# Two groups of head pairs in an RWKV-7 stage: staggered by one segment of the inversion, or by half a tile

## Chip, cores, metric

One Trainium2 chip, 8 cores, one sequence of the batch per core, no exchange between cores. The metric is the device time in microseconds of the slowest core. Engines in the rows: PE is TensorE, DVE is VectorE, ACT is ScalarE, POOL is GpSimd, SP is SyncE, which issues the transfers.

## What is computed

A decoder block with two token mixers. The change lies in the first of them, the RWKV-7 mixer with its state recurrence over 4096 positions and 12 heads of 64:

```python
def rwkv7_mix(pr, pk, pv, pw, pa, pg, ...):
    wf = (w0 + jnp.tanh(pw) @ w2).astype(f32)
    decay = jnp.exp(-jnp.exp(-jax.nn.softplus(-wf) - 0.5))
    a = jax.nn.sigmoid((a0 + pa @ a2).astype(f32))
    gate = (jax.nn.sigmoid(pg) @ g2).astype(f32)
    kk = kk / jnp.maximum(jnp.linalg.norm(kk, axis=-1, keepdims=True), 1e-12)
    k = pk.astype(f32) * (1.0 + (a - 1.0) * k_a.astype(f32))
    ...
    def step(state, inp):                       # rwkv7_recurrence
        sa = -jnp.einsum('bhvk,bhk->bhv', state, kk_t)
        state = (state * w_t[:, :, None, :]
                 + sa[..., None] * (kk_t * a_t)[:, :, None, :]
                 + v_t[..., None] * k_t[:, :, None, :])
        y = jnp.einsum('bhvk,bhk->bhv', state, r_t)
    ...
    yn = ((y - mean) * lax.rsqrt(var + GN_EPS)) * lnx_w + lnx_b
    return ((yn + bonus) * gate) @ w_a
```

Ahead of it stand RMSNorm, modulation and the projection `w_in`; behind it dilated window attention, the gated merge and a SwiGLU feed-forward.

## The kernel before

The kernel is one program of five stages in series, with a barrier between them: projection (writes PT to HBM), `phaseB_rwkv`, attention, merge, feed-forward. Only `phaseB_rwkv` is touched.

It goes over 32 tiles of 128 positions. The 12 heads are six pairs (`hp` 0 to 5), each with buffers of its own: `Ft[hp]` (float32), `Ht[hp]` (bf16) and a state `Sbd[:, hp]`. `rkv_g`, `twl_g`, `al_g` and `sgl_g` hold the inputs of a group of two tiles, in two sets, loaded by `load_group` from PT; `ya_g` holds the outputs of a group and is stored at its end.

The work of a tile is a list `steps` of instructions as functions of `hp`, cut into 27 segments by `seg(kind)`. I count them from 0, by the line of their `seg` call:

- 0 (L953): decay, a and gate projections on TensorE, evicted by VectorE and ScalarE (sigmoid). 1 (L966): a sigmoid. 2 (L969): cumulative sums by a float32 matmul with TRI, exponentials on ScalarE. 3 (L978): square on ScalarE, sum over the head on TensorE (bones), logarithm on ScalarE.
- 4 and 5 (L985, L1008): elementwise products on VectorE and GpSimd. 6 (L1011): bonus sum. 7 (L1016): four transposes. 8 (L1023): score matrices, masked on VectorE.
- 9 (L1042): the level masks (`mlev`) for the triangular inverse. Per pair two 128x128 products on VectorE, two 128x896 products on GpSimd, and one addition of the identity on GpSimd.
- 10 to 21 (L1057 and L1063, kind "inv"): the inverse of a triangular matrix by six levels of doubling. Even segments: two 128x128 matmuls a pair (A) and a copy on ScalarE. Odd segments: an identity matmul of 512 columns and four of 128 (B), and an eviction, on VectorE at levels 1, 3 and 5 and on ScalarE at levels 2, 4 and 6. Each level needs the one before.
- 22, 23 (L1077, L1086): products with the inverse. 24 (L1097, kind "pm"): output and state update with `Sbd`. 25, 26 (L1123, L1132): group norm, bonus and gate, into `ya_g`.

The order is written out by hand. `P.op` appends an instruction to the stream of its engine and works out the semaphores to wait for; nothing is reordered later, so each engine does its instructions in the order in which they are emitted. `ps` segments are emitted pair by pair, `ew` and `pm` segments instruction by instruction for all six pairs. The PSUM bank of a product is taken by `B(hp, k)` from a counter that runs over all eight banks. Each run of `inv` segments is emitted for two groups, pairs 0 to 2 (G0) and 3 to 5 (G1), with G1 one segment behind. All other segments follow each other for six pairs. All instructions are issued by the lambda at L1153, so that all rows of the stage carry this line.

Of the kernel before, what the change touches and what calls it, by code (L numbers as in the profile page):

```python
# [829 lines left out]
def phaseB_rwkv(nc, P, sb, ps, psb, PT, YA, par, pcol, b_par, w2, a2, g2, w0row, tmasks, dbg=False):  # L830
    CDEC = math.exp(-0.5)
    NP = 6
    with ExitStack() as es:
# [84 lines left out]
        def tile_body(n):  # L918
            TPG = GT // 128
            gi, s2 = n // TPG, (n // TPG) % 2  # L920
            if n % TPG == 0 and gi + 1 < NG:
# [233 lines left out]
            def emit_seg_pair(si, hp):  # L1155
                curh[0] = {}
                for (eng, fn, rd, wr) in steps[bounds[si]:bounds[si + 1]]:
                    emit_one(eng, fn, rd, wr, hp)

            si = 0  # L1160
            nseg = len(bounds) - 1
            while si < nseg:
                kind = segkind.get(bounds[si], "ps")
                if kind == "ew":
                    for (eng, fn, rd, wr) in steps[bounds[si]:bounds[si + 1]]:
                        for hp in range(npr):
# [2 lines left out]
                    si += 1
                elif kind == "pm":  # L1170
                    dicts = [{} for _ in range(npr)]
                    for (eng, fn, rd, wr) in steps[bounds[si]:bounds[si + 1]]:
                        for hp in range(npr):
                            curh[0] = dicts[hp]
                            emit_one(eng, fn, rd, wr, hp)
                    si += 1
                elif kind == "inv" and npr == NP:
                    sj = si
                    while sj < nseg and segkind.get(bounds[sj], "ps") == "inv":
                        sj += 1  # L1180
                    ninv = sj - si
# [27 lines left out]
```

How the kernel before makes its waits and increments, by code:

```python
        def run(name, e):  # L145
            for waits, fn, semh, inc in P.streams[name]:
                for (s, v) in waits:
                    e.wait_ge(s, v)
                if fn is not None:
                    ins = fn(e)
                    ins.then_inc(semh, inc)
```

## Time and profile before

| | |
|---|---|
| Runs | 7684.5 us median of 2 (7649.8 and 7719.3) |
| The profiled execution | 7649.4 us, span of the slowest core 7647.9 us |
| Spans of the 8 cores | 7617.0 to 7647.9 us |
| Busy: PE, DVE, ACT, POOL | 4334.6, 3222.9, 2654.6, 2348.4 us |
| ACT_TABLE_LOAD in the RWKV stage | 63 of 1283 ns |
| Mean granted TensorE clock, slowest core | 0.735 |

The profile is of one execution, on its slowest core. Busy times are sums of the instructions' durations. PEclk is the granted TensorE clock, 1.00 being the upper level of 2.4 GHz and 0.50 the lower of 1.2 GHz. In the rows, `ps` is PSUM, `x12` twelve instructions that were merged into a row, and the brackets hold the idle time before a row and what ended it.

### The profile page before, as it was taken

What the parts mean: (1) busy time and instruction counts of PE and PEld (TensorE: products, weight loads), DVE (VectorE), ACT (ScalarE), POOL (GpSimd) and SP (SyncE); (2) the same over time, 40 slices, a digit from 0 to 9 for tenths busy, and PEclk for the clock granted to TensorE, in tenths of its full rate; (3) what the DMA queues carried; (4) which work ended last, traced back from release to release, by engine and by line L of the source; (5) the groups of instructions that cost most, each with busy time, mean ns of one, the idle gap of its engine ahead of it and who ended that gap; (6) DMA issues with size and microseconds to landing.
All of it is one profiled execution on the core that took longest, in us unless ns stands there. A gap on an engine that the chain in (4) does not pass through costs nothing.

```text
span 7647.9 us, 110199 instructions; the slowest of 8 cores (7617.0 to 7647.9 us)
## 1 busy us (share of the span) xinstructions
PE 4334.6 (57%) x30904; PEld 2868.5 (38%) x30904; DVE 3222.9 (42%) x6094; ACT 2654.6 (35%) x7007; POOL 2348.4 (31%) x3040
## 2 busy tenths in 40 slices
PE   8178689355455545554555455333336517767776
PEld 8033234233333333333333333211112216656665
DVE  0443410466555655565556655434333302222222
ACT  0434123344455445444544455322201102222222
POOL 0001420445544554455445544200023330000000
PEclk9689999676667666666766676555567758888888
DMA  4222122100000000000000000101043250000000
GB/s 137 83 83 100 61 94 105 36 10 10 10 10 6 6 10 10 10 10 10 10 8 3 10 10 3 36 34 38 2 143 116 99 193 23 23 31 26 23 23 23
DMA packets 185100, 320.54 MB, mean 42 GB/s; under 512 B 5696, under 2 KB 117440, under 8 KB 174912
## 3 DMA queue, kind: packets, MB, share of 16 engines
q1 hardware_dynamic: 184512, 313.49, 12.1%
q8 instruction: 272, 4.46, 0.2%
q14 instruction: 316, 2.59, 0.1%
HBM read 214.90 MB, written 98.57 MB: 41 GB/s over the span
## 4 chain that ended last, share of the span: by engine, by line
PE 51%; DVE 13%; ACT 12%; POOL 10%; issue 10%; DMA 4%; ACTq 0%; DVEq 0%; POOLq 0%; SPq 0%
PE ps L1153 19%; PE ps L414 9%; POOL Ht L1153 5%; PE ps L795 4%; PE ps L799 4%; DVE Ht L1153 4%; PE ps L808 4%; ACT Ft L1153 3%; PE ps L235 2%; ACT Ht L1153 2%; ACT pT L600 2%; DVE Ft L1153 2%; DVE pT L604 2%; PE ps L720 2%; POOL Ft L1153 1%
## 5 line engine op out<-in xcount | busy, mean ns | idle before, releaser
L1153 PE MATMUL ps<-Ht 128*128 128x128 bf16 (+2 forms) x10368 | 1124.6, 248 | 706.0 <-DVE Ht L1153 646.5
L1153 ACT ACTIVATE Ht<-ps 128x256 bf16<-128x256 f32 (+3 forms) x2304 | 839.4, 481 | 1456.5 <-PE ps L1153 1436.9
L1153 PEld LDWEIGHTS ps<-Ht 128*128 128x128 bf16 (+1 forms) x10368 | 796.0, 109 | 1081.3 <-issue 897.4
L414 PE MATMUL ps<-hT,wbf 128*128 128x512 bf16 x3456 | 773.9, 383 | 104.8 <-POOL wbf L393 93.0
L1153 POOL TENSOR_TENSOR Ht<-Ht,mlev 128x896 bf16<-128x896 bf16 x384 | 705.0, 1874 | 225.9 <-DVE Ht L1153 191.7
L1153 POOL TENSOR_TENSOR Ft<-Ft 128x128 f32<-128x128 f32 x576 | 243.8, 448 | 1144.4 <-PE ps L1153 770.4
L1153 DVE TENSOR_TENSOR Ht<-Ht,mlev 128x128 bf16<-128x128 bf16 x384 | 578.4, 1576 | 0.0
L414 PEld LDWEIGHTS ps<-hT,wbf 128*128 128x128 bf16 x3456 | 338.7, 98 | 511.1 <-issue 123.3
L795 PE MATMUL ps<-h,wfi 128*128 128x256 bf16 x2816 | 392.1, 286 | 213.9 <-ACT h L788 213.9
L1153 ACT ACTIVATE Ft<-ps 128x128 f32<-128x128 f32 (+1 forms) x1536 | 391.5, 303 | 350.6 <-PE ps L1153 308.8
L1153 DVE CAST Ht<-ps 128x512 bf16<-128x512 f32 x576 | 376.3, 688 | 277.2 <-PE ps L1153 270.8
L824 POOL TENSOR_TENSOR x1f<-tmpF,x1f 128x256 f32<-128x256 f32 x128 | 94.7, 740 | 1278.3 <-DVE tmpF L821 1269.2
L1153 PE MATMUL ps<-Ht,identB 128*128 128x512 bf16 x1152 | 469.2, 407 | 0.0
L1153 PE MATMUL ps<-Ht,bones 128*128 128x128 bf16 x384 | 99.6, 261 | 633.7 <-DVE Ht L1153 438.8
L1153 POOL TENSOR_TENSOR Ht<-Ft 128x128 bf16<-128x128 f32 x768 | 358.1, 502 | 143.1 <-DVE Ft L1153 143.1
L795 PEld LDWEIGHTS ps<-h,wfi 128*128 128x128 bf16 x2816 | 286.0, 102 | 264.6 <-issue 221.1
L799 PE MATMUL ps<-h,wfi 128*128 128x256 bf16 x2816 | 384.2, 282 | 0.0
L803 DVE TENSOR_TENSOR actT<-ps,su 128x256 bf16<-128x256 f32 x352 | 149.5, 425 | 533.9 <-PE ps L795 512.7
L1153 DVE SCALAR_TENSOR_TENSOR Ft<-rkv_g,par,Ft 128x128 f32<-128x128 bf16 x192 | 73.0, 446 | 600.6 <-ACT Ft L1153 600.5
L1153 PE MATMUL ps<-TRI,Ft 128*128 128x256 f32 x384 | 160.0, 601 | 280.6 <-ACT Ft L1153 280.6
L808 PE MATMUL ps<-actT,wfo 128*128 128x256 bf16 x2816 | 310.0, 273 | 10.9 <-DVE actT L803 10.9
L1153 PEld LDWEIGHTS ps<-Ht,bones 128*128 128x128 bf16 x384 | 39.7, 103 | 702.2 <-issue 702.0
(196 smaller groups left out, 7620.2 us busy)
## 6 DMA issues: line engine op xcount, KB each, us to landing
PT<-stg SPq DMA_DIRECT2D x54, 1024.0 KB, 3.9
wstg<-w_in SPq DMA_DIRECT2D x13, 2048.0 KB, 10.3
wa_t<-w_ada SPq DMA_DIRECT2D x8, 3072.0 KB, 13.9
stgF<-w_ffn_in SPq DMA_DIRECT2D x40, 512.0 KB, 4.9
rkv_g<-PT SPq DMA_DIRECT2D x16, 1152.0 KB, 6.7
qkv<-PT SPq DMA_DIRECT2D x18, 1024.0 KB, 9.9
xt<-xT SPq DMA_DIRECT2D x8, 2048.0 KB, 7.5
x_t<-xT SPq DMA_DIRECT2D x8, 2048.0 KB, 15.5
```

What stands on the lines that cost most here:

```text
L235: P.op("pe", lambda e, t=t, j=j, kc=kc, jj=jj: e.matmul(ps[6][:, jj:jj + 1], lhsT=t[:, kc, j * 128:(j + 1) * 128], rhs=sc[:, kc:kc + 1], s ...
L414: P.op("pe", lambda e, pi=pi, s=s, kc=kc, tsl=tsl: e.matmul(ps[pi][:], lhsT=wbf[s][:, kc, :], rhs=hT[:, kc, tsl], start=(kc == 0), stop=(k ...
L600: P.op("act", lambda e, bank=bank, slot=slot, h=h: e.activation(out=pT[slot][:, h, :], in_=ps[bank][:, 0:256], func=AF.Exp, scale=0.125), ...
L604: P.op("dve", lambda e, slot=slot, h=h: e.tensor_tensor(out=pT[slot][:, h, :], in0=pT[slot][:, h, :], in1=maskT[:], op=ALU.mult), reads=[b ...
L720: P.op("pe", lambda e, po=po, kc=kc, js=js: e.matmul(ps[po][:], lhsT=wo[:, kc, js], rhs=merged[:, kc, :], start=(kc == 0), stop=(kc == 7)) ...
L795: P.op("pe", lambda e, pu=pu, kc=kc, hc=hc: e.matmul(ps[pu][:, 0:T2], lhsT=wfi[:, kc, hc * 128:(hc + 1) * 128], rhs=h2[:, kc, :], start=(k ...
L799: P.op("pe", lambda e, pg=pg, kc=kc, hc=hc: e.matmul(ps[pg][:, 0:T2], lhsT=wfi[:, kc, DFF + hc * 128:DFF + (hc + 1) * 128], rhs=h2[:, kc, ...
L803: P.op("dve", lambda e, pg=pg, si=si, hc=hc: e.tensor_tensor(out=actT[:, hc, :], in0=ps[pg][:, 0:T2], in1=su[si][:], op=ALU.mult), reads=[ ...
L808: P.op("pe", lambda e, pf=pf, hc=hc, jc=jc: e.matmul(ps[pf][:, 0:T2], lhsT=wfo[:, hc, jc * 128:(jc + 1) * 128], rhs=actT[:, hc, :], start= ...
L824: P.op("pool", lambda e, jc=jc, tb=tb, xt=xt, s2=s2: e.tensor_tensor(out=xt[:, jc, :], in0=tb[:], in1=xt[:, jc, :], op=ALU.add), reads=[bt ...
L1153: P.op(eng, lambda e, c=rec: getattr(e, c.name)(*c.args, **c.kwargs), reads=rd(hp), writes=wr(hp))
```

## The change

The 27 segments stay as they are; what is changed is the order in which they are emitted. `tile_body` no longer emits but returns `pre`, `post`, `nseg` and `emit_seg(si, pairs)`. One loop over all segments of all tiles emits segment i for G0 and then segment i - LAG for G1, with LAG = 27 // 2 = 13, over tile boundaries. The stagger by one segment inside the inversion is gone. `pre` (the load of the next group) and `post` (the store) go with G1. The cut diff:

```diff
-            if n % TPG == 0 and gi + 1 < NG:
-                load_group(gi + 1)
+            def pre():
+                if n % TPG == 0 and gi + 1 < NG:
+                    load_group(gi + 1)
...
-                elif kind == "inv" and npr == NP:
...
-                    g0, g1 = (0, 1, 2), (3, 4, 5)
-                    for t in range(ninv + 1):
-                        for j in range(3):
-                            if t < ninv:
-                                emit_seg_pair(si + t, g0[j])
-                            if t >= 1:
-                                emit_seg_pair(si + t - 1, g1[j])
-                    si = sj
                 else:
-                    for hp in range(npr):
-                        emit_seg_pair(si, hp)
-                    si += 1
+                    for hp in pairs:
+                        curh[0] = {}
+                        for (eng, fn, rd, wr) in ops:
+                            emit_one(eng, fn, rd, wr, hp)
...
+        nseg0 = get_desc(0)["nseg"]
+        LAG = nseg0 // 2
+        total = NTL * nseg0
+        G0, G1 = (0, 1, 2), (3, 4, 5)
+        for i in range(total + LAG):
+            if i < total:
+                n, si = divmod(i, nseg0)
+                dsc = get_desc(n)
+                dsc["emit_seg"](si, G0)
+            j = i - LAG
+            if j >= 0:
+                n, si = divmod(j, nseg0)
+                dsc = get_desc(n)
+                if si == 0:
+                    dsc["pre"]()
+                dsc["emit_seg"](si, G1)
+                if si == nseg0 - 1:
+                    dsc["post"]()
```

ScalarE, from the state update of one tile to the next tile's sigmoid (segments 24 to 1), before. `gneps` marks segment 26, `ps,par` the first sigmoid of segment 0:

```order
L1153 ACTIVATE Ft<-ps 128x128 x18
L1153 ACTIVATE Ft<-Ft,gneps 128x128 x6
L1153 ACTIVATE Ft<-Ft 128x128 x6
L1153 ACTIVATE Ft<-Ft,par 128x128 x6
L1153 ACTIVATE Ft<-ps,par 128x128
```

The same stretch of ScalarE now, for one group. `Ht<-ps 128x256` is the copy of an A segment of the other group's inversion, `Ht<-ps 128x512` an eviction of its B segment:

```order
L1155 ACTIVATE Ht<-ps 128x256 x3
L1155 ACTIVATE Ft<-ps 128x128 x9
L1155 ACTIVATE Ht<-ps 128x256 x3
L1155 ACTIVATE Ft<-Ft,gneps 128x128 x3
L1155 ACTIVATE Ft<-Ft 128x128 x3
L1155 ACTIVATE Ft<-Ft,par 128x128 x3
L1155 ACTIVATE Ht<-ps 128x512 x3
L1155 ACTIVATE Ft<-ps,par 128x128
```

Each step of the inversion's evictions stands between two segments of the other group, and each segment appears once for each group in a tile.

TensorE, from segment 24 to the next tile's segment 0, before; the inversion stands ahead of it, as one run for six pairs:

```order
L1153 MATMUL ps<-Sbd,Ht 128x128 x6
L1153 MATMUL ps<-Ht,Sbd 128x128 x6
L1153 MATMUL ps<-Ht 64x128 x24
L1153 MATMUL ps<-Ht 128x128 x12
L1153 MATMUL ps<-Ft,bonesF 128x256 x6
L1153 MATMUL ps<-lw,twl_g 128x128
```

And now. The first row is segment 10 (A of level 1) of one group, which reads the level masks; `Sbd` is segment 24 of the other; `identB` with 512 columns is B of level 1 of the first, and `bonesF` segment 25 of the other:

```order
L1155 MATMUL ps<-Ht 128x128 x6
L1155 MATMUL ps<-Sbd,Ht 128x128 x3
L1155 MATMUL ps<-Ht,Sbd 128x128 x3
L1155 MATMUL ps<-Ht 64x128 x12
L1155 MATMUL ps<-Ht 128x128 x6
L1155 MATMUL ps<-Ht,identB 128x512
L1155 MATMUL ps<-Ht 128x128 x4
L1155 MATMUL ps<-Ht,identB 128x512
L1155 MATMUL ps<-Ht 128x128 x4
L1155 MATMUL ps<-Ht,identB 128x512
L1155 MATMUL ps<-Ht 128x128 x4
L1155 MATMUL ps<-Ft,bonesF 128x256 x3
```

The state update of one group has moved between two segments of the other group's inversion, behind the matmuls that read the other group's level masks.

## Rows read from the trace of the kernel before

**Rows 1.** Windows over the run: range, length, busy us (instructions), TensorE clock, DMA.

```profile
1390.00:4878.00 3488.00, 1805.43 (x14396) 1235.44 (x14395) 2034.52 (x4224) 1661.62 (x5247) 1785.09 (x2490) 0.68 0.03 8
4878.00:7648.00 2770.00, 1541.20 (x12120) 1117.74 (x12120) 807.85 (x1418) 613.84 (x1217) 374.32 (x357) 0.72 0.17 57
```

**Rows 2.** Windows of one tile by stretch, same columns.

```profile
2899.90:2920.30 20.40, 10.41 (x68) 7.78 (x67) 7.62 (x30) 14.14 (x52) 10.29 (x24) 0.67 0.02 7
2920.30:2934.00 13.70, 6.61 (x18) 4.38 (x18) 0.00 (x0) 9.58 (x33) 5.72 (x12) 0.62 0.42 117
2934.00:2947.00 13.00, 0.01 (x1) 0.04 (x1) 12.94 (x32) 0.52 (x3) 11.21 (x24) 0.50 0.00 1
2947.00:2952.60 5.60, 5.56 (x42) 3.88 (x42) 3.08 (x13) 3.04 (x6) 0.00 (x0) 0.54 0.02 3
...
2959.00:2978.50 19.50, 0.74 (x4) 0.27 (x4) 19.50 (x19) 0.77 (x2) 19.50 (x13) 0.50 0.00 1
2978.50:3001.40 22.90, 22.50 (x242) 16.60 (x243) 12.71 (x19) 17.80 (x48) 3.14 (x3) 0.90 0.01 2
...
sum 108.60, PE 56.08 PEld 38.66 DVE 62.84 ACT 52.02 POOL 55.90; mean PE 7.01 PEld 4.83 DVE 7.85 ACT 6.50 POOL 6.99
```

**Rows 3.** Waits of that tile: engine <- releaser: us, times, longest.

```profile
PE ps L1153 <- DVE Ht L1153: 34.4, 8, 17.4
```

**Rows 4.** Timeline of TensorE in that tile: start us, us, instruction, [idle before].

```profile
2898.91 1.01 PE L1153 MATMUL ps<-Ht,Sbd 128*128 128x128 bf16 x6
2899.85 3.74 PE L1153 MATMUL ps<-Ht 128*64 128x128 bf16 x36
2904.60 4.42 PE L1153 MATMUL ps<-Ft,bonesF 128*128 128x256 f32 x12 [1.00 <-ACT Ft L1153]
...
2920.26 5.11 PE L1153 MATMUL ps<-TRI,Ft 128*128 128x256 f32 x12 [8.99 <-ACT Ft L1153]
...
2979.84 0.63 PE L1153 MATMUL ps<-Ht,identB 128*128 128x512 bf16 x1
...
2980.94 0.64 PE L1153 MATMUL ps<-Ht,identB 128*128 128x512 bf16 x1
...
2983.12 0.38 PE L1153 MATMUL ps<-Ht,identB 128*128 128x512 bf16 x1
...
2983.67 0.38 PE L1153 MATMUL ps<-Ht,identB 128*128 128x512 bf16 x1
```

**Rows 5.** Windows of 3 us in the tile, columns as in Rows 1.

```profile
2980.00:2983.00 3.00, 3.00 (x22) 2.05 (x20) 1.97 (x3) 1.42 (x4) 1.64 (x2) 0.51 0.00 0
```

**Rows 6.** Timeline of ScalarE in that tile.

```profile
2909.28 1.85 ACT L1153 ACTIVATE Ft<-Ft,gneps 128x128 f32<-128x128 f32 x6
...
2912.23 2.40 ACT L1153 ACTIVATE Ft<-Ft,par 128x128 f32<-128x128 f32 x6
2914.65 1.28 ACT L1153 ACT_TABLE_LOAD   x1
2915.95 0.37 ACT L1153 ACTIVATE Ft<-ps,par 128x128 f32<-128x128 f32 x1
...
2919.71 1.29 ACT L1153 ACTIVATE Ft<-Ft 128x128 f32<-128x128 f32 x6
...
2922.83 3.97 ACT L1153 ACTIVATE Ft<-ps 128x256 f32<-128x256 f32 x12
2926.69 0.39 ACT L1153 ACTIVATE Ht<-rkv_g,par 128x128 bf16<-128x128 bf16 x1
...
2927.72 0.39 ACT L1153 ACTIVATE Ht<-rkv_g,par 128x128 bf16<-128x128 bf16 x1
...
2984.81 6.28 ACT L1153 ACTIVATE Ht<-ps 128x512 bf16<-128x512 f32 x17 [0.49 <-PE ps L1153]
```

**Rows 7.** Page, costliest groups: busy, mean ns, idle before.

```profile
L1153 DVE CAST Ht<-ps 128x512 bf16<-128x512 f32 x576 | 376.3, 688 | 277.2 <-PE ps L1153 270.8
```

**Rows 8.** Timeline of GpSimd in that tile.

```profile
2952.96 22.03 POOL L1153 TENSOR_TENSOR Ht<-Ht,mlev 128x896 bf16<-128x896 bf16 x12 [7.13 <-DVE Ht L1153]
2974.95 6.68 POOL L1153 TENSOR_TENSOR Ht<-Ht,ident 128x512 bf16<-128x512 bf16 x6
```

More of the change, by code:

```diff
@@ L1153, in emit_one, with emit_seg @@
                 P.op(eng, lambda e, c=rec: getattr(e, c.name)(*c.args, **c.kwargs), reads=rd(hp), writes=wr(hp))
[L1155 to L1162, printed above, removed]
+            def emit_seg(si, pairs):
                 kind = segkind.get(bounds[si], "ps")
+                ops = steps[bounds[si]:bounds[si + 1]]
@@ L1164, in tile_body @@
                 if kind == "ew":
[L1165 to L1166 removed]
+                    for (eng, fn, rd, wr) in ops:
+                        for hp in pairs:
                             curh[0] = {}
                             emit_one(eng, fn, rd, wr, hp)
[L1169 removed]
                 elif kind == "pm":
[L1171 to L1173 removed]
+                    dicts = {hp: {} for hp in pairs}
@@ L1174, in tile_body @@
+                    for (eng, fn, rd, wr) in ops:
+                        for hp in pairs:
                             curh[0] = dicts[hp]
                             emit_one(eng, fn, rd, wr, hp)
-                    si += 1
-                elif kind == "inv" and npr == NP:
[L1178 to L1181, printed above, removed]
-                    g0, g1 = (0, 1, 2), (3, 4, 5)
-                    for t in range(ninv + 1):
-                        for j in range(3):
-                            if t < ninv:
-                                emit_seg_pair(si + t, g0[j])
-                            if t >= 1:
-                                emit_seg_pair(si + t - 1, g1[j])
-                    si = sj
-                else:
-                    for hp in range(npr):
-                        emit_seg_pair(si, hp)
-                    si += 1
@@ L1206, in phaseB_rwkv, with post @@
-        for n in range(int(os.environ.get('KNT', S // 128))):
-            tile_body(n)
+                else:
+                    for hp in pairs:
+                        curh[0] = {}
+                        for (eng, fn, rd, wr) in ops:
+                            emit_one(eng, fn, rd, wr, hp)
+            def post():
+                if n % TPG == TPG - 1:
+                    P.dma("sp", YAv[:, :, gi * GT:(gi + 1) * GT], ya_g[s2][:], b_ya[s2], reads=[b_ya[s2]])
+                if dbg and n == NTL - 1:
+                    P.barrier()
+                    DBGF = nc.dram_tensor("DBGF", [128, NF, 128], F32, kind="ExternalOutput").ap()
+                    DBGH = nc.dram_tensor("DBGH", [128, NH, 128], BF16, kind="ExternalOutput").ap()
+                    DBGS = nc.dram_tensor("DBGS", [128, NP, 128], BF16, kind="ExternalOutput").ap()
+                    bd = P.buf("dbgd")
+                    P.dma("sp", DBGF[:, :, :], Ft[0][:], bd)
+                    P.dma("sp", DBGH[:, :, :], Ht[0][:], bd)
+                    P.dma("sp", DBGS[:, :, :], Sbd[:], bd)
```

22 lines of the change are left out of this document (10 added, 12 removed).

## The prediction

> **What bounds the kernel now.** I read the windows over the whole run first. The RWKV stage, the only one that the change touches, takes 1390 to 4878 us, 3488 of the 7648 us of the span, and in it no engine is busy for more than 2034.5 us (VectorE), with TensorE at 1805.4, ScalarE at 1661.6 and GpSimd at 1785.1 [rows 1]. No engine is the bound there, so waits are. The windows of one tile come next [rows 2]. The tile takes 108.6 us, and 32 such tiles make 3475 us. In each stretch something else is the limit. While the level masks are made (2959.0 to 2978.5), VectorE and GpSimd are busy all the time and TensorE for 0.74 us of 19.5. In the inversion (2978.5 to 3001.4), TensorE is busy for 22.5 of 22.9 us. The elementwise stretch at 2934.0 belongs to VectorE and GpSimd, and those at 2899.9 and 2920.3 are mostly ScalarE's. The waits of the same tile agree: TensorE's longest single wait for VectorE is 17.4 us, behind the masks [rows 3]. So the tile is a chain of stretches in series: 22.9 us of inversion with six pairs, and 85.7 us of all else.
>
> **What the change does.** It removes no arithmetic. It takes away the stagger of the two groups inside the inversion (G1 one segment behind G0), and it puts G1 thirteen segments, half a tile, behind G0. While one group, X, inverts (segments 10 to 21), the other, Y, does segments 24 to 26 and 0 to 8, segment by segment in turn. The promise is plain: Y's VectorE work beside X's TensorE work. What decides it is that each engine takes its instructions in the order written. A segment of the inversion for three pairs is short, and its next step on TensorE needs an eviction that stands on ScalarE or VectorE behind a whole segment of Y. The next segment of Y stands behind X's in turn.
>
> **The sum.** I walk one half tile, from X's first inversion matmul to the same point with the groups exchanged, at the lower TensorE clock (granted 0.50, the 1.2 GHz level). Waiting for an engine's queue is counted where it falls. Terms for X, the inversion with three pairs:
> - Level 1, matmuls A: the pairs come free one identity addition apart, about 1.1 us each [rows 8]. 2.3 us.
> - Matmuls B, one pair: from 2979.84 to 2980.94 is A plus B, 1.10 us, 0.87 of it B; three pairs 2.6 us [rows 4]. They are bare on the path at levels 1, 3, 4 and 6. Level 2's are hidden behind Y's ScalarE work and level 5's behind Y's VectorE work.
> - Level 2: three copies on ScalarE at 0.37 (17 in 6.28 us [rows 6]) and 0.5 us before the first, 1.6 us, and its eviction behind segment 26, 1.4 us.
> - Level 3: the first copy and B, 3.1. Level 4: copies 1.1, B and the last eviction 3.4.
> - Level 5: three casts on VectorE, 0.688 us each [rows 7], pitch a little less, 1.9 us. Then level 6: its first copy, 0.5 us, and B, 2.6.
> - Sum for X: 2.3 + 2.6 + 1.6 + 1.4 + 3.1 + 1.1 + 3.4 + 2.4 + 2.6 = 20.5 us.
>
> Terms for Y, halves of what six pairs take now, with what doesn't halve added:
> - Segment 24, the state update: half of 3.74 and of the 1.01 us ahead of it, with 0.5 for the wait on VectorE's sum between them, 2.9. Segment 25: half of 4.42, 2.2 [rows 4].
> - Segment 26: from its first ScalarE instruction at 2909.28 to the table load at 2914.65 is 5.4 us for six; half is 2.7, and 0.4 for the VectorE product that no longer hides: 3.1 [rows 6].
> - Segment 0: a table load of 1.28, and three pairs of (2919.71 - 2915.95) / 6 = 0.63: 3.2 [rows 6].
> - Segment 2: 1.2 us to the first result, a table load of 1.3, and half of 3.97: 4.5 [rows 4, 6].
> - Segment 3: ScalarE square, TensorE, ScalarE log, in turn, 1.03 to 1.07 us a pair (2926.69 to 2927.72): 2.7 before TensorE is free for X [rows 6].
> - Segments 4 and 5: half of the 13.0 us at 2934.0 is 6.5; with the exp ahead and the r_k product behind, 7.4 [rows 2].
> - Segments 7 and 8 up to the first level mask: half of the 5.6 us at 2947.0, 2.9 [rows 2].
> - Level masks: six at 22.03 / 12 = 1.84 us and one identity addition, 1.15 us, with 0.2 to TensorE: 12.4 [rows 8]. Nothing covers them. X is past its inversion by then, and X's segment 24 stands on TensorE behind Y's segment 10, which waits for them.
> - Sum for Y: 2.9 + 2.2 + 3.1 + 3.2 + 4.5 + 2.7 + 7.4 + 2.9 + 12.4 = 41.3 us.
>
> Together 61.8 us a half tile at the lower clock. Y's 41.3, doubled, is 82.6 a tile, next to the 85.7 us that the same work takes now. X's 20.5, doubled, is 41, where the inversion now costs 22.9. With six pairs, two groups hide each other's evictions, and TensorE warms up and runs at 1.00. With three pairs each level waits for its own evictions and for Y's queue. ScalarE also switches its function table four times a tile instead of two (now one load at 2914.65 and one ahead of 2922.83 [rows 6]), which is in the terms of segments 0 and 2.
>
> **The clock** is the term that I can only bound. At the lower level A plus B of a pair is 1.10 us. At the upper level it is 0.55 us (2983.12 to 2983.67) [rows 4]. If TensorE had the upper level from Y's segment 0 on, B at level 3 would be 1.3 us shorter with 0.4 at segment 2, level 4's 1.2, segment 7's 0.6, level 6's 1.3 and an eviction's 0.4: 5.2 us off, 56.6 a half. The first 8 us come out of a 12 us pause, as the inversion does now, where the clock is still 0.51 in 2980 to 2983 [rows 5], so nothing is saved there. TensorE is less continuous than in today's inversion, with pauses of 3 to 5 us behind segments 0, 3 and 4. I take a third of the saving: 60.0 us a half.
>
> **Ends.** Between the 64 starts of an inversion lie 63 halves, 3780 us. Ahead of them G0 does segments 0 to 9 alone, about 35 us by the terms above, and the first half lacks Y's segments 24 to 26, -8. At the end G1 does segments 10 to 26 alone, about 35. That is 3842 us, against 3488. Plus 354 us on the profiled execution's 7649.4 us gives 8003; I say 8005. The median of the runs of before, 7684.5, is 35 us above that execution, which is their scatter (7649.8 to 7719.3), and the other stages stay as they are.
>
> **Transfers.** Group loads are now issued when G1 enters the group, half a tile later than G0, and so one and a half tiles, over 160 us, ahead of G0's first use. They take some 20 us of a tile at most now (DMA busy 0.42 of the 13.7 us at 2920.3 [rows 2]). They cost nothing, nor does the later store; if a load were late, it would be once in two tiles.
>
> **A rule against a row.** ScalarE's table load takes 1.28 us, and the activation after it starts at 2915.95, 0.02 us behind it, on an engine that had worked until 2914.63 [rows 6]. Half tiles have two such loads, and the sum has them at 1.3 us each. If each cost another 1.4 us around it, a half would be 62.8 us and the run 8003 + 63 x 2.8 = 8179 us. The Trainium skill (ScalarE: Activation LUTs, section What ACT_TABLE_LOAD costs) gives about 1283 ns for the load and about 1380 ns for a drain, 2.66 us a switch. The row shows the first and not the second, so I give that case little.
>
> **Rivals.**
> - *The overlap works.* If Y's work covered the inversion but for half of X's 20.5 us, a half would be 41.3 + 10.3 - 1.7 (the clock) = 49.9, the stage 62 + 63 x 49.9 = 3206 and the run 7367 us. For it speaks that no engine is over 60% busy in the stage [rows 1] and that X and Y want different engines. Against it is the order: copies of X stand behind Y's exps and logs. It becomes faster by 2% (153 us) where a half falls under 52 us. Chance 0.15.
> - *The upper clock holds.* 56.6 us a half: 62 + 63 x 56.6 = 3628, 140 above now, 7790. Half of these cases would be within 2%. Chance 0.17.
> - *Table switches cost double,* 8179 us, 0.04.
> - *More waits than I see* (VectorE and GpSimd holding each other up between groups, banks of PSUM coming back late), 2 us or more a half: above 8130. Chance 0.06.
> - My own case, 57.5 to 62 us a half: 7847 to 8130, 0.58.
>
> Slower by 2% needs a half over 56.8 us. So slower 0.58 + 0.04 + 0.06 + half of 0.17, less a little for errors of the walk, 0.73; within 2%, about what a measurement of this kernel can tell from no change, 0.12; faster 0.15. The range, 7640 to 8170 us, leaves out the faster rival and the worst ends. The likeliest case alone is 7847 to 8130.
>
> **What would show it.** A steady tile near 120 us, with the group of masks and identity additions as the longest pause of TensorE, twice a tile and 11 to 12 us each. Table loads in the stage near 127 instead of 63. Granted clock in the stage between 0.55 and 0.75. TensorE's waits for ScalarE up. VectorE's and GpSimd's busy time per tile about as now. I am wrong if a half tile is under 55 us: then X's levels lie beside Y's segments after all. If the half is right but masks are not bare, other terms are too small.

## The result, and the profile after

The changed kernel takes 8125.0 us (median of 11 runs, 8032.4 to 8371.2) against 7717.8 us of the kernel before (10 runs, 7645.6 to 7928.1). The ratio is 1.050, with a 95% interval of 1.044 to 1.056: slower. Set on the 7649.4 us of the profiled execution that the prediction's sum was made against, the ratio gives 8033 us; the span of the profiled execution of the changed kernel is 8063.9 us. The two medians lie above these figures because of runs in which the cores of one die got a lower TensorE clock; the ratios leave such runs out, and of the kernel with LAG = 6 below only one run of six is left by that rule.

The page of the changed kernel, its span, the busy times and two of the costliest groups:

```profile
span 8063.9 us, 108250 instructions; the slowest of 8 cores (8013.0 to 8063.9 us)
...
PE 4620.7 (57%) x30617; PEld 3014.0 (37%) x30904; DVE 3120.2 (39%) x6094; ACT 2803.3 (35%) x7071; POOL 2344.3 (29%) x3040
...
L1155 PE MATMUL ps<-Ht 128*128 128x128 bf16 (+2 forms) x10368 | 1364.8, 271 | 1176.8 <-POOL Ht L1155 592.8
...
L1155 DVE CAST Ht<-ps 128x512 bf16<-128x512 f32 x576 | 373.1, 683 | 423.3 <-ACT Ft L1155 378.6
```

The stage in one window (columns as in Rows 1), and ScalarE's table loads in it:

```profile
1419.00:5295.00 3876.00, 2067.68 (x14202) 1373.52 (x14393) 1933.00 (x4223) 1809.04 (x5311) 1781.85 (x2493) 0.67 0.03 7
```

```profile
L1155 ACT ACT_TABLE_LOAD x127 | 162.9, 1283 | 148.3 <-PE ps L1155 147.2
```

Next to [rows 1] the stage takes 3876 us instead of 3488. VectorE is busy for 1933.0 us instead of 2034.5 and GpSimd for 1781.9 instead of 1785.1: no engine has more to do but TensorE (2067.7 us after 1805.4, at a clock of 0.67 after 0.68) and ScalarE (1809.0 after 1661.6). TensorE's instructions are the same ones. The mean of the `ps<-Ht` matmuls goes up from 248 to 271 ns, since more of the inversion's run at the lower clock. ScalarE has 127 table loads after 63. VectorE's casts had 277.2 us of idle time ahead of them [rows 7] and now have 423.3.

I measure the stage in what follows on one core, core 7 in every run, by the state updates on VectorE, which stand in each tile once for each pair: from the first of tile 0 to the last of tile 31, 31 tiles, or 31.5 where G1 runs half a tile behind. Before and after (median, then first and last start in us):

```profile
L1153 DVE SCALAR_TENSOR_TENSOR Sbd<-Sbd,Ft,ps x384: 264/280/315, 1485.8 to 4875.1; 64x64 bf16<-64x64 bf16 x192
```

```profile
L1155 DVE SCALAR_TENSOR_TENSOR Sbd<-Sbd,Ft,ps x384: 264/280/295, 1476.6 to 5251.1; 64x64 bf16<-64x64 bf16 x192
```

3389.3 / 31 = 109.3 us a tile before, and 3774.5 / 31.5 = 119.8 us after. The second is a mean that takes in the short ends of the stage, where one group works alone. A steady tile is read from the level masks of G1 in tile 0 and in tile 31 on the same core:

```profile
1457.53 11.04 POOL L1155 TENSOR_TENSOR Ht<-Ht,mlev 128x896 bf16<-128x896 bf16 x6 [8.89 <-DVE Ht L1155]
...
5203.16 11.04 POOL L1155 TENSOR_TENSOR Ht<-Ht,mlev 128x896 bf16<-128x896 bf16 x6 [7.96 <-DVE Ht L1155]
```

3745.6 / 31 = 120.8 us.

A half tile on the slowest core, from the first level mask of one group on GpSimd to that of the other:

```profile
2944.11 11.04 POOL L1155 TENSOR_TENSOR Ht<-Ht,mlev 128x896 bf16<-128x896 bf16 x6 [7.97 <-DVE Ht L1155]
...
3004.61 11.05 POOL L1155 TENSOR_TENSOR Ht<-Ht,mlev 128x896 bf16<-128x896 bf16 x6 [8.60 <-DVE Ht L1155]
```

60.5 us; single halves of the stage lie between 58.8 and 61.5 us, but for the first, of 52.6. Its waits:

```profile
ACT Ht L1155 <- PE ps L1155: 21.7, 12, 8.2
...
PE ps L1155 <- ACT Ht L1155: 11.5, 11, 3.4
PE ps L1155 <- POOL Ht L1155: 9.9, 3, 8.5
```

The longest single wait of TensorE, 17.4 us in [rows 3], is now 8.5 us, but it comes twice a tile, and eleven waits of TensorE for ScalarE's evictions stand beside it, 11.5 us in all. In the kernel before such waits made 7.1 us, eight of them, in a whole tile.

### The profile page after: what moved, and what is told of

Read it like the earlier page. It is cut to its first block, busy times and chain, and to the rows that moved or that the text cites. A ratio compares the mean times of both kernels' runs of the same rounds, so it can differ in the third digit from the quotient of the medians.

```text
span 8063.9 us, 108250 instructions; the slowest of 8 cores (8013.0 to 8063.9 us)
## 1 busy us (share of the span) xinstructions
PE 4620.7 (57%) x30617; PEld 3014.0 (37%) x30904; DVE 3120.2 (39%) x6094; ACT 2803.3 (35%) x7071; POOL 2344.3 (29%) x3040
## 3 DMA queue, kind: packets, MB, share of 16 engines
q1 hardware_dynamic: 184512, 313.49, 11.6%
## 4 chain that ended last, share of the span: by engine, by line
PE 48%; DVE 19%; ACT 13%; issue 11%; POOL 5%; DMA 3%; DVEq 0%; ACTq 0%; POOLq 0%; SPq 0%
PE ps L1155 17%; DVE Ht L1155 11%; PE ps L414 9%; PE ps L795 4%; PE ps L799 4%; PE ps L808 4%; ACT Ht L1155 3%; ACT Ft L1155 3%; PE ps L235 2%; POOL Ht L1155 2%; ACT L1155 2%; DVE Ft L1155 2%; ACT pT L600 2%; DVE pT L604 2%; PE ps L720 2%
## 5 line engine op out<-in xcount | busy, mean ns | idle before, releaser
L1155 PE MATMUL ps<-Ht 128*128 128x128 bf16 (+2 forms) x10368 | 1364.8, 271 | 1176.8 <-POOL Ht L1155 592.8
L1155 PEld LDWEIGHTS ps<-Ht 128*128 128x128 bf16 (+2 forms) x10368 | 922.7, 121 | 1713.5 <-issue 1573.1
L1155 ACT ACTIVATE Ht<-ps 128x256 bf16<-128x256 f32 (+3 forms) x2304 | 916.6, 437 | 1408.1 <-PE ps L1155 1378.0
L414 PE MATMUL ps<-hT,wbf 128*128 128x512 bf16 x3387 | 800.2, 394 | 111.7 <-POOL wbf L393 93.6
L1155 DVE CAST Ht<-ps 128x512 bf16<-128x512 f32 x576 | 373.1, 683 | 423.3 <-ACT Ft L1155 378.6
L1155 PE MATMUL ps<-Ht,identB 128*128 128x512 bf16 x960 | 511.9, 533 | 0.0
L1155 DVE TENSOR_TENSOR Ht<-Ht,mlev 128x128 bf16<-128x128 bf16 x384 | 495.2, 1353 | 0.0
L795 PEld LDWEIGHTS ps<-h,wfi 128*128 128x128 bf16 x2816 | 285.6, 102 | 265.1 <-issue 221.3
L1155 DVE TENSOR_TENSOR Ht<-ps,mask 128x512 bf16<-128x512 f32 x384 | 261.2, 680 | 256.4 <-PE ps L1155 256.4
L799 PEld LDWEIGHTS ps<-h,wfi 128*128 128x128 bf16 x2816 | 285.4, 101 | 43.2
```

The source lines that it names most:

```text
L414: P.op("pe", lambda e, pi=pi, s=s, kc=kc, tsl=tsl: e.matmul(ps[pi][:], lhsT=wbf[s][:, kc, :], rhs=hT[:, kc, tsl], start=(kc == 0), stop=(k ...
L795: P.op("pe", lambda e, pu=pu, kc=kc, hc=hc: e.matmul(ps[pu][:, 0:T2], lhsT=wfi[:, kc, hc * 128:(hc + 1) * 128], rhs=h2[:, kc, :], start=(k ...
L799: P.op("pe", lambda e, pg=pg, kc=kc, hc=hc: e.matmul(ps[pg][:, 0:T2], lhsT=wfi[:, kc, DFF + hc * 128:DFF + (hc + 1) * 128], rhs=h2[:, kc, ...
L1155: P.op(eng, lambda e, c=rec: getattr(e, c.name)(*c.args, **c.kwargs), reads=rd(hp), writes=wr(hp))
```

## The walk beside the trace

The rows at which a term of the walk ends, on TensorE, ScalarE and VectorE, from X's first inversion matmul at 2956.90 to Y's at 3017.41:

```profile
2956.90 0.37 PE L1155 MATMUL ps<-Ht 128*128 128x128 bf16 x2 [8.52 <-POOL Ht L1155]
...
2959.18 0.53 PE L1155 MATMUL ps<-Sbd,Ht 128*128 128x128 bf16 x3
...
2963.95 0.63 PE L1155 MATMUL ps<-Ht,identB 128*128 128x512 bf16 x1
...
2964.80 1.84 PE L1155 MATMUL ps<-Ft,bonesF 128*128 128x256 f32 x6
2966.48 0.50 PE L1155 MATMUL ps<-Ht 128*128 128x128 bf16 x6
...
2977.91 2.11 PE L1155 MATMUL ps<-TRI,Ft 128*128 128x256 f32 x6
...
2985.95 0.63 PE L1155 MATMUL ps<-Ht,identB 128*128 128x512 bf16 x1
...
2999.05 0.31 PE L1155 MATMUL ps<-identB,Ht 128*128 128x128 bf16 x1
...
3000.33 0.63 PE L1155 MATMUL ps<-Ht,identB 128*128 128x512 bf16 x1
...
3017.41 0.37 PE L1155 MATMUL ps<-Ht 128*128 128x128 bf16 x2 [7.91 <-POOL Ht L1155]
```

```profile
2967.71 1.00 ACT L1155 ACTIVATE Ft<-Ft,gneps 128x128 f32<-128x128 f32 x3
...
2970.56 1.54 ACT L1155 ACTIVATE Ht<-ps 128x512 bf16<-128x512 f32 x3
2972.12 1.28 ACT L1155 ACT_TABLE_LOAD   x1
...
2975.30 0.93 ACT L1155 ACTIVATE Ht<-ps 128x256 bf16<-128x256 f32 x3
...
2982.39 0.93 ACT L1155 ACTIVATE Ht<-ps 128x256 bf16<-128x256 f32 x3
2983.18 0.42 ACT L1155 ACTIVATE Ht<-rkv_g,par 128x128 bf16<-128x128 bf16 x1
...
2989.31 0.70 ACT L1155 ACTIVATE Ft<-Ft 128x128 f32<-128x128 f32 x3
```

```profile
2996.87 1.87 DVE L1155 CAST Ht<-ps 128x512 bf16<-128x512 f32 x3
```

| Term | Predicted | Measured | From, to |
|---|---|---|---|
| X: release of three pairs | 2.3 | 2.3 | 2956.90, 2959.18 |
| Y: segment 24 | 2.9 | 3.1 | to 2962.24 (three B, 0.855 each, ahead of 2964.80) |
| X: B, level 1 | 2.6 | 2.6 | to 2964.80 |
| Y: segment 25 | 2.2 | 1.7 | to 2966.48 |
| X: copies, level 2 | 1.6 | 1.2 | to 2967.71 |
| Y: segment 26 | 3.1 | 2.9 | to 2970.56 |
| X: evictions, level 2 | 1.4 | 1.6 | to 2972.12 |
| Y: table load, segment 0 | 3.2 | 3.2 | to 2975.30 |
| X: copy and B, level 3 | 3.1 | 2.6 | to 2977.91 |
| Y: segment 2 with its load | 4.5 | 4.5 | to 2982.39 |
| X: copies, level 4 | 1.1 | 0.8 | to 2983.18 |
| Y: segment 3 | 2.7 | 2.8 | to 2985.95 |
| X: B and eviction, level 4 | 3.4 | 3.4 | to 2989.31 |
| Y: segments 4 and 5 | 7.4 | 7.6 | to 2996.87 |
| X: casts, level 5, and a copy | 2.4 | 2.2 | to 2999.05 |
| Y: segments 7 and 8 | 2.9 | 3.0 | 2999.05 to 3000.33, and 3002.90 to 3004.61 |
| X: B, level 6 | 2.6 | 2.6 | 3000.33, and 2.57 on |
| Y: level masks | 12.4 | 12.8 | 3004.61 to 3017.41 |
| Sum | 61.8 (60.0 with the clock) | 60.5 | |

(3002.90 is 3000.33 and three B of 0.857 us.) Y's terms are 41.4 us measured for 41.3, X's 19.1 for 20.5. The B matmuls at levels 1, 3, 4 and 6 take 0.855 us a pair with an identity matmul of 0.63 us, the time of the lower clock. The granted clock was up elsewhere, as at 2965 to 2971, and down at 2974 to 2977 for level 3:

```profile
2965.00:2971.00 6.00, 4.59 (x37) 3.07 (x36) 3.68 (x12) 4.72 (x16) 3.42 (x9) 0.96 0.00 0
2974.00:2977.00 3.00, 1.17 (x9) 0.93 (x10) 0.48 (x1) 2.64 (x11) 0.00 (x0) 0.50 0.00 0
```

What follows: the chain that the prediction followed through the queues is the chain of the changed kernel. It does not yet follow that the lag is what costs the time. That needed experiments.

## Experiments

**The lag taken back, all else as changed.** The edit:

```diff
-        LAG = nseg0 // 2
+        LAG = 0
```

> The changed kernel with LAG = 0: the same loop and the same emission in groups of three pairs, but both groups in the same segment of the same tile, so the inversions stand beside each other again. Theory (each group's inversion is bare on the path, twice a tile, because of the lag): back to the time of the kernel before, ratio to it 0.99 to 1.01, a tile of about 108 us. Rival 1 (the cost lies in the new loop or in emitting three pairs at a time): stays near 1.05. Rival 2 (the stagger by one segment was needed inside the inversion): 1.01 to 1.03.

Ratio 1.042 (1.030 to 1.053), not 1.00. The state updates of its trace:

```profile
L1155 DVE SCALAR_TENSOR_TENSOR Sbd<-Sbd,Ft,ps x384: 264/280/296, 1485.4 to 5195.4; 64x64 bf16<-64x64 bf16 x192
```

3710.0 / 31 = 119.7 us a tile, 10.4 more than in the kernel before; a steady tile with the lag of thirteen is 120.8. Over the stage the lag adds 64 us (3774.5 for 3710.0), 0.8% of the run, which is also the step from 1.042 to 1.050: about 1 us a tile (35 us), and 29 us at the ends, where one group works alone. So rival 1 and rival 2 were right together, and my theory in that form was not: most of the loss stands without any lag. It comes with the loop, which emits every segment by threes and has no stagger. The trace of a tile shows where. From the first level mask to the first identity matmul, and the inversion (windows, columns as in Rows 1), and TensorE's first inversion segment:

```profile
2944.80:2974.60 29.80, 6.05 (x37) 2.63 (x35) 18.81 (x34) 1.92 (x5) 28.73 (x18) 0.55 0.00 1
2974.60:3001.20 26.60, 23.64 (x254) 16.77 (x252) 11.41 (x18) 18.07 (x49) 0.00 (x0) 0.92 0.01 2
```

```profile
2960.11 0.37 PE L1155 MATMUL ps<-Ht 128*128 128x128 bf16 x2 [0.70 <-DVE Ht L1155]
2972.21 0.37 PE L1155 MATMUL ps<-Ht 128*128 128x128 bf16 x2 [11.73 <-POOL Ht L1155]
```

The pairs of G0 are free at 2960.11, but TensorE's next instruction is segment 10 of G1, and its masks come behind those of G0 and G0's identity additions. So TensorE stands for 11.7 us. The two stretches are 29.8 and 26.6 us, and 25.8 and 23.2 us in the kernel before.

**A lag between.**

```diff
-        LAG = nseg0 // 2
+        LAG = 6
```

> The changed kernel with LAG = 6: the last levels of one group's inversion lie beside the first levels of the other's, the rest alone. Theory: about half of each inversion is bare, and one group's level masks lie behind levels of the other's inversion only as far as its queue lets them, so between the two kernels, ratio 1.01 to 1.05. Rival (any lag gives the same overlap of engines and what costs is contention between groups): 1.05, or above. If masks were hidden behind the other group's inversion, it would be under 1.00.

```profile
L1155 DVE SCALAR_TENSOR_TENSOR Sbd<-Sbd,Ft,ps x384: 264/280/295, 1485.6 to 5090.4; 64x64 bf16<-64x64 bf16 x192
```

3604.8 / 31.2 = 115.5 us a tile. Its profiled execution took 7872.1 us, 1.029 times the 7649.4 us before, the lowest of six runs (7872.1 to 8197.2); for this kernel there is no ratio with an interval. It is inside the 1.01 to 1.05 expected, and it shows that the lag is not neutral everywhere. With six segments, part of the inversions overlap, and so do part of one group's masks with the other's levels. Which of these gives the 4 to 5 us was not tried.

**Half of the inversion left out, in both kernels.** In levels 4 to 6 each segment keeps one matmul of one column:

```diff
             for lvl in range(1, 7):
                 seg("inv")
+                if lvl > 3:
+                    for k in (2, 3):
+                        if k == 3:
+                            seg("inv")
+                        add("pe", lambda hp, k=k: (lambda e: e.matmul(ps[B(hp, k)][:, 0:1], lhsT=identB[:], rhs=identB[:, 0:1], start=True, stop=True)),
+                            lambda hp: [b_c], lambda hp, k=k: [psb[B(hp, k)]])
+                    continue
```

> The changed kernel with levels 4 to 6 of the inversion left out (each of their 6 segments keeps one matmul of one column a pair, so that the segments stand where they stood); the result is not the reference's. Theory (a group's inversion is bare): in the walk levels 4 to 6 of X are 1.1 + 3.4 + 1.9 + 0.5 + 2.6 = 9.5 us a half tile, less about 1 for what is kept, so 8.5 x 64 = 540 us less than the changed kernel (450 to 600), about 7500 to 7600 us. Rival (the inversion lies beside the other group's work, and something else costs): under 200 us less.

> The kernel before with levels 4 to 6 left out in the same way; the result is not the reference's. Theory: half of the 22.9 us stretch, 11.2 us a tile less about 1.5 for what is kept, so 9.7 x 32 = 310 us less than the kernel before (260 to 350), ratio 0.955 to 0.966. Together with the run above: the three levels cost 1.6 to 1.8 times as much in the changed kernel. Rival (an inversion costs the same in both): the same 310 us in both.

```profile
L1162 DVE SCALAR_TENSOR_TENSOR Sbd<-Sbd,Ft,ps x384: 264/280/295, 1476.4 to 4779.3; 64x64 bf16<-64x64 bf16 x192
```

```profile
L1160 DVE SCALAR_TENSOR_TENSOR Sbd<-Sbd,Ft,ps x384: 262/280/315, 1483.2 to 4581.3; 64x64 bf16<-64x64 bf16 x192
```

In the changed kernel 3302.9 / 31.5 = 104.9 us a tile, 14.9 less; in the kernel before 3098.1 / 31 = 99.9, 9.4 less. (The other cores of that run have 100.1 to 101.5 us, so 7.8 to 9.2 less; in the changed kernel all cores agree within 0.1 us.) The ratios to the kernel before are 0.984 (0.976 to 0.992) and 0.965 (0.956 to 0.975); on 7649.4 us the first is 504 us less than the changed kernel's 1.050, the second 265 us less than the kernel before. The three levels cost 1.6 times as much in the changed kernel by the tiles of core 7, up to 1.9 times by the other cores and by the runs, where 1.6 to 1.8 was expected. The rival, an inversion hidden beside the other group's work, would have shown under 200 us. So the inversion is bare, twice a tile.

**The two parts of the loop, put into the kernel before.** First without the stagger:

```diff
-                    for t in range(ninv + 1):
-                        for j in range(3):
-                            if t < ninv:
-                                emit_seg_pair(si + t, g0[j])
-                            if t >= 1:
-                                emit_seg_pair(si + t - 1, g1[j])
+                    for t in range(ninv):
+                        for hp in range(6):
+                            emit_seg_pair(si + t, hp)
```

> The kernel before without the stagger of the two groups inside the inversion: each of the twelve segments for six pairs in a row. The run with LAG = 0 has this order of the inversion, and there it took 26.6 us (first identity matmul at 2974.6 to the last at 3001.2) against 23.2 us (2978.7 to 3001.9) in the kernel before. If that is the stagger, this kernel loses 3.4 us a tile, 110 us, ratio 1.008 to 1.020. If the stagger is worth nothing, 1.00, and the loss with LAG = 0 lies wholly in the emission of other segments by threes.

```profile
L1153 DVE SCALAR_TENSOR_TENSOR Sbd<-Sbd,Ft,ps x384: 265/280/316, 1482.1 to 5020.9; 64x64 bf16<-64x64 bf16 x192
```

Ratio 1.020 (1.006 to 1.033); 3538.8 / 31 = 114.2 us a tile, 4.8 more where 3.4 was expected. Then segments 9 and 24 by threes:

```diff
                 if kind == "ew":
-                    for (eng, fn, rd, wr) in steps[bounds[si]:bounds[si + 1]]:
-                        for hp in range(npr):
+                    for grp in (((0, 1, 2), (3, 4, 5)) if si == 9 else ((0, 1, 2, 3, 4, 5),)):
+                        for (eng, fn, rd, wr) in steps[bounds[si]:bounds[si + 1]]:
+                            for hp in grp:
...
                 elif kind == "pm":
+                    for grp in ((0, 1, 2), (3, 4, 5)):
```

> The kernel before with two segments emitted by threes as in the changed kernel, pairs 0 to 2 and then 3 to 5: the level masks (segment 9) and the state update (segment 24). With LAG = 0 the stretch from the first level mask to the first identity matmul took 29.8 us against 25.8, since TensorE's first inversion segment for pairs 3 to 5 waits behind both groups' masks, and the state update about 2 us longer. Theory (sharing one segment among six pairs is what the changed kernel gives up): 5.8 us a tile more, 185 us, ratio 1.015 to 1.035; with the run above the two make most of the loss with LAG = 0. Rival (emission by threes costs nothing by itself): within 1%.

```profile
L1153 DVE SCALAR_TENSOR_TENSOR Sbd<-Sbd,Ft,ps x384: 265/280/295, 1476.1 to 4964.3; 64x64 bf16<-64x64 bf16 x192
```

Ratio 1.016 (1.0005 to 1.032); 3488.2 / 31 = 112.5 us a tile, 3.2 more where 5.8 was expected. The trace of core 7 has both parts. From segments 22 and 23 (`ps<-Ht 128x64`) to segment 25 (`bonesF`), which holds the state update, are 11.7 and 12.1 us in two tiles, after 10.4 and 10.6 in the kernel before: 1.4 us more where about 2 were expected. From the first level mask to segments 22 and 23 are 52.5 us after 50.8: the masks by threes cost 1.7 us, not 4. TensorE does level 1 of one pair of G0 and then stands for G1's masks:

```profile
3011.86 0.37 PE L1153 MATMUL ps<-Ht 128*128 128x128 bf16 x2 [10.87 <-POOL Ht L1153]
```

That is 27.4 us behind the first mask (2984.49), but in the kernel before G1's first inversion matmul comes at about 26.6 (2952.96 to some 2979.6) as well. I had priced the stretch to its first identity matmul, which is G0's, and G0's is not late here. Together the two make 8.0 of the 10.4 us that LAG = 0 loses. The other 2.4, from the segments that I left in sixes or from both parts at once, are open.

**The table loads left out.**

```diff
-  ... in_=ps[B(hp, 0)][:, 128:256], func=AF.Sigmoid, bias=pcol("a0", hp), scale=1.0)
+  ... in_=ps[B(hp, 0)][:, 128:256], func=AF.Square, bias=pcol("inv_freq", 0), scale=0.1)
...
-  ... out=F(hp, 1), in_=F(hp, 0), func=AF.Sigmoid)
+  ... out=F(hp, 1), in_=F(hp, 0), func=AF.Square, scale=0.1)
```

> The changed kernel with the two sigmoids of segments 0 and 1 replaced by a square (scaled by 0.1), so that ScalarE needs no other function table and the four table loads of a tile fall away; the result is not the reference's. By the walk each load is on the path with 1.28 to 1.3 us: 2.6 us a half tile, 63 x 2.6 = 163 us less than the changed kernel, ratio to the kernel before 1.029. If a switch costs twice the load's row: 335 us less, 1.006. If the loads lie beside other waits: under 50 us less.

```profile
L1155 DVE SCALAR_TENSOR_TENSOR Sbd<-Sbd,Ft,ps x384: 265/280/295, 1485.3 to 5109.6; 64x64 bf16<-64x64 bf16 x192
```

Ratio 1.028 (1.020 to 1.036), with 1.029 expected; 3624.3 / 31.5 = 115.1 us a tile, 4.7 less for four loads, 1.2 us each. Both loads of a half tile are on the path, with about what their rows show. The Trainium skill (ScalarE: Activation LUTs, What ACT_TABLE_LOAD costs) adds a drain of 1.38 us to each load, 2.66 us a switch. This doubled price does not show here: the measurement decides for 1.2 to 1.3 us a switch in this place.

**TensorE kept busy while it waits for the masks.** 80 matmuls ahead of each segment 10:

```diff
+                if si == 10:
+                    kb = rr[0] % 8
+                    for _ in range(80):
+                        P.op("pe", lambda e, kb=kb: e.matmul(ps[kb][:, 0:128], lhsT=identB[:], rhs=identB[:], start=True, stop=True),
+                             reads=[b_c], writes=[psb[kb]])
                 dsc["emit_seg"](si, G0)
...                                                   # and the same ahead of emit_seg(si, G1)
```

> The changed kernel with 80 matmuls of 128 columns (identity by identity, into the bank that is written next anyway) ahead of each segment 10, in TensorE's 8 us pause for the level masks; nothing reads their result. If the pause leaves TensorE at the lower clock and that costs what the walk says: B of level 1 1.3 us less, the other group's state update 1.0, segment 25 1.1, together 3.4 us a half tile, 215 us less; as 80 matmuls at 0.107 us are 8.6 us and may run past the masks by 0.5 us, 100 to 215 us less, ratio 1.022 to 1.037. If the clock is no part of the loss: within 30 us of the changed kernel, or more time.

```profile
L1155 DVE SCALAR_TENSOR_TENSOR Sbd<-Sbd,Ft,ps x384: 265/280/297, 1487.2 to 5244.3; 64x64 bf16<-64x64 bf16 x192
```

Ratio 1.051 (1.043 to 1.059), and 17 us less by the state updates (3757.1 after 3774.5), where 100 to 215 us were expected. 3757.1 / 31.5 = 119.3 us a tile, 0.5 less. The clock did go up, but did not stay:

```profile
2925.00:2928.00 3.00, 1.42 (x23) 1.10 (x20) 1.23 (x3) 0.11 (x1) 2.65 (x3) 1.00 0.00 0
2928.00:2931.00 3.00, 1.25 (x9) 0.76 (x10) 0.69 (x3) 1.04 (x3) 1.59 (x2) 0.90 0.00 0
2931.00:2934.00 3.00, 3.00 (x27) 2.31 (x27) 0.19 (x1) 1.08 (x6) 0.00 (x0) 0.53 0.01 3
```

It is 1.00 at 2925 to 2928, with the 80 matmuls just ended, and 0.53 again at 2931 to 2934, where the state update and the first B of level 1 run; between them, at 2928 to 2931, TensorE had nine matmuls in 3 us. So most of the work that was to gain had the lower clock once more. The state update took 3.0 us after 3.1 in the changed kernel (1.0 less was expected), B of level 1 1.8 after 2.6 (1.3 less expected; the clock rose within it), segment 25 1.4 after 1.7 (1.1 less expected).

```profile
2934.62 1.51 PE L1155 MATMUL ps<-Ft,bonesF 128*128 128x256 f32 x6
```

Of the 0.8 us gained at this row (7.1 us behind X's first matmul at 2927.53, 7.9 in the changed kernel), 0.4 is gone at the start of segment 26 on ScalarE (2937.91: 3.3 us behind the row, 2.9 in the changed kernel). The A matmuls of level 2 wait there for VectorE's evictions, and ScalarE's copies for them. B of levels 3 and 4 ran at 0.855 us a pair, as without the filler. So the filler buys little here, in part since the clock fell again, in part since another engine ends the stretch. What the upper clock would be worth at levels 3 to 6 this run does not show.

**Level masks of the second head on VectorE, in both kernels.**

```diff
-                add("pool", lambda hp, h=h: (lambda e: e.tensor_tensor(out=Ht[hp][:, 42 + 14 * h:49 + 14 * h, :],
+                add("pool" if h == 0 else "dve", lambda hp, h=h: (lambda e: e.tensor_tensor(out=Ht[hp][:, 42 + 14 * h:49 + 14 * h, :],
```

> The changed kernel with the 128x896 level masks of the second head of each pair on VectorE instead of GpSimd (those of the first stay). Theory (the level masks are bare on the path, 12.4 us a half tile): GpSimd does three products of 1.84 us from 1.1 us after the first score, VectorE starts its three behind the 4.8 us of score masks, at an unknown 0.5 to 1.0 us each; the first pair comes free some 8 us after the first mask instead of 12.2, 4.4 us less a half, 63 x 4.4 = 280 us less than the changed kernel (150 to 330), ratio to the kernel before about 1.014. Rival (the masks lie behind the other group's inversion): under 80 us less. Rival 2 (VectorE and GpSimd block each other, VectorE's products taking as long as GpSimd's): no gain.

> The kernel before with the same move. GpSimd's six products run from 2952.96 to 2964, VectorE's six from the end of the score masks at 2961.4, blocked until 2964 by GpSimd and then at 0.5 to 1.0 us each; the first inversion matmul would come at about 2968 instead of 2976.35, some 8 us less a tile, 32 x 8 = 260 us less (150 to 330), ratio 0.957 to 0.98. If the theory on bare masks is right, both kernels gain about as much; if only one of them has bare masks, only that one gains.

```profile
L1155 DVE SCALAR_TENSOR_TENSOR Sbd<-Sbd,Ft,ps x384: 265/280/295, 1463.7 to 5006.1; 64x64 bf16<-64x64 bf16 x192
```

```profile
L1153 DVE SCALAR_TENSOR_TENSOR Sbd<-Sbd,Ft,ps x384: 265/280/315, 1479.9 to 4657.7; 64x64 bf16<-64x64 bf16 x192
```

Changed kernel: ratio 1.017 (1.011 to 1.023), 3542.4 / 31.5 = 112.5 us a tile, 3.7 less a half for 4.4 expected. Kernel before: 0.973 (0.967 to 0.979), 3177.8 / 31 = 102.5 us a tile, 6.8 less for 8 expected. The masks are bare in both, twice six of them in the one, twelve in the other. The products with `mlev` on the two engines in the second kernel (min, median and max, in ns):

```profile
L1153 DVE TENSOR_TENSOR Ht<-Ht,mlev x576: 210/213/1908, 1433.1 to 4615.3; 128x128 bf16<-128x128 bf16 x128, 128x896 bf16<-128x896 bf16 x64
L1153 POOL TENSOR_TENSOR Ht<-Ht,mlev x192: 1869/1877/1880, 1424.6 to 4609.4; 128x896 bf16<-128x896 bf16 x192
```

The maximum on VectorE, 1908 ns, is the length of GpSimd's product, 1877, while the median of 213 ns is what a 128x128 product takes undisturbed. In the kernel before the median was 1907: almost each of these small products waited a whole one of GpSimd's. The Trainium skill (SBUF — State Buffer, section SBUF: two separate sides) says that the port pair that VectorE shares with GpSimd is locked for a whole instruction, and counts VectorE operations with two SBUF inputs among those that wait; the rows agree.

**Most of the masks and the identity addition on VectorE.** As above, with

```diff
+                add(lambda hp, h=h: "pool" if h == 0 and hp < 3 else "dve", ...     # the kernel before
+                add(lambda hp, h=h: "pool" if h == 0 and hp % 3 < 2 else "dve", ... # the changed kernel
...
-            add("pool", lambda hp: (lambda e: e.tensor_tensor(out=TallV(hp), ...
+            add("dve", lambda hp: (lambda e: e.tensor_tensor(out=TallV(hp), ...
```

> The kernel before with most of the level masks on VectorE: of the twelve 128x896 products a tile GpSimd keeps three (first head of pairs 0 to 2, done before the score masks end), VectorE does nine, and the identity addition too. VectorE's product took 0.55 to 0.61 us in the run with half of them moved, GpSimd's 1.88. After the score masks VectorE has 1.8 + 4.7 + 1.9 us of such work, and the first pair is free about 5 us behind them, at 2966 to 2968 on the clock of the tile in Rows 2 instead of 2976.35: 8 to 11 us less a tile, 260 to 350 us, ratio 0.955 to 0.966. If VectorE becomes the bound of the stage (it is the busiest engine of it), the gain stays near that of the run with half moved, 0.973.

> The changed kernel with the same move (GpSimd keeps the first head's masks of two pairs of each group, VectorE does the rest and the identity additions). The term of 12.4 us a half tile, 3.7 less with half of the products moved, should fall by 5.5 to 6 in all: 63 x 5.7 = 360 us less than the changed kernel, ratio to the kernel before 0.995 to 1.010. If the lag pays once the bare masks are gone, it comes below the kernel of the run above; by the theory it stays 3 to 5% above that one, since the inversion of three pairs stays bare in each half.

```profile
L1153 DVE SCALAR_TENSOR_TENSOR Sbd<-Sbd,Ft,ps x384: 265/280/315, 1476.4 to 4554.9; 64x64 bf16<-64x64 bf16 x192
```

```profile
L1155 DVE SCALAR_TENSOR_TENSOR Sbd<-Sbd,Ft,ps x384: 265/280/296, 1463.5 to 4768.3; 64x64 bf16<-64x64 bf16 x192
```

Kernel before with it: ratio 0.955 (0.947 to 0.963), 7344.2 us median against 7728.5, 3078.5 / 31 = 99.3 us a tile, 10.0 less. It is faster than both kernels. Changed kernel with it: 0.985 (0.970 to 1.000), 3304.8 / 31.5 = 104.9, 14.9 less, 7.5 a half tile where I expected 5.5 to 6. Between the two, the emission by threes with the lag costs 5.6 us a tile, 5.6% of the tile and 3.1% of the run (0.985 by 0.955), where 3 to 5% was expected; before it was 10.5, 9.6%. A small part of it is not the order's: VectorE does nine of twelve products in the one kernel and eight in the other. So even with short masks the changed order does not pay. The products as they stand on VectorE now (busy us, mean ns):

```profile
L1153 DVE TENSOR_TENSOR Ht<-Ht,mlev 128x896 bf16<-128x896 bf16 x288 | 159.2, 614 | 0.0
...
L1153 DVE TENSOR_TENSOR Ht<-Ht,mlev 128x128 bf16<-128x128 bf16 x384 | 57.0, 214 | 0.0
```

128x896, with one input broadcast, takes 0.614 us on VectorE, 1.88 us on GpSimd.

## Why the prediction came out right, and where its reasons did not

1. *No engine is the bound; the tile is a chain in series.* Right. Leaving out table loads, levels and masks each shortened the tile, by about what the walk had for it on the path.
2. *The inversion is bare in each half tile.* Right: 19.1 us of a half lie on X's steps, and the three levels cost at least 1.6 times as much as before.
3. *The level masks are bare.* Right: 12.4 predicted, 12.8 measured, and 7.5 of them could be taken away, with the identity additions. The sign named for it was off: TensorE's pause for them was to be 11 to 12 us and is 8.5, since TensorE still has the last scores and X's products with the inverse (segments 22 and 23) to do while the first masks are made.
4. *Table loads.* Right: 127, at 1.2 us each.
5. *The clock, 5.2 us between its bounds, a third taken.* The half came out at 60.5 for 60.0, and the stage's clock at 0.67 in the range named, but the term itself failed, and the agreement here is luck. It had 3.8 of its 5.2 us on B of levels 3, 4 and 6, and these ran at the lower clock, 0.855 us a pair; one saving by the clock came at a place that it did not name, segment 25 (1.7 for 2.2). The 1.3 us between 61.8 and 60.5 are these 0.5, another 1.2 by which the copies of levels 2 to 4 (at level 3 with B) were priced too high, and small terms that mostly went the other way. The rival of 7790 us needed the upper clock from segment 0 on, and it wasn't there; what it would have been worth was not measured.
6. *Ends.* 3842 us for the stage, 3876 measured. On the slowest core the first of the 64 inversions starts at 1452.95 and the last at 5254.08: 3801 us for the 63 halves, where 3772 were predicted (3780 less the 8 of the first). Ahead of them are 34 us for 35, behind them 41 for 35.
7. *What I missed: the comparison behind the sum.* I wrote that the lag gives up two groups that hide each other's evictions, as if undoing the lag would bring that back. With LAG = 0 in the new loop the tile takes 119.7 us, so 10.4 of the 11.5 us by which a steady tile is longer stand without any lag, and they belong to the loop: no stagger (4.8 us a tile), segments by threes (at least 3.2 us for the masks and the state update), and 2.4 that are open. With half a tile of lag the parts are others. The inversions take 38.2 us a tile (twice 19.1) where LAG = 0 has 26.6, and all else takes 82.8 (twice 41.4) where it has 93.1, so that 11.6 us lost stand against 10.3 won. That they nearly cancel is a matter of this lag, since a lag of six gives 115.5. The number was right because the walk priced the order as it stands and never needed the cause apart.
8. *Beside the sum.* On the slowest core the stage starts at 1419 us, where it started at 1390 in the profiled execution before, while on core 7 the first state update comes at 1476.6 us and came at 1485.8 before. These starts differ from core to core (1473 to 1512 us in the changed kernel), so that these 29 of the 416 us between the two spans are not the change's.

## What to carry to other kernels

When two chains are interleaved in engines that take their work in the written order, walk one period through all queues and charge each step where its engine is still held by the other chain; busy shares say nothing about it. Before a lag is judged, run the same loop with a lag of zero: the new emission may cost most of what the lag was blamed for, and a lag adds time at the ends, where one group works alone (29 us here). And look first for a stretch in which one engine works alone at a poor price: moving the masks from GpSimd to VectorE gave 4.5%, about as much as the reordering cost.

## What the runs showed of the hardware

- A bf16 product of 128x896 with two inputs in SBUF, one of them broadcast, takes 0.614 us on VectorE and 1.88 us on GpSimd, and VectorE's small products beside it wait for its whole length (median 1907 ns, 213 ns undisturbed).
- A table load costs 1.2 us of time here, little less than its row of 1.283 us, with no drain beside it.
- 80 matmuls in a pause raised the granted clock to 1.00, and 3 us of sparse matmuls behind them were followed by 0.53. A pause filled like that gave 0.5 us of a tile of 119.8 here.
